# Moving two PSUM readings of the FFN's seven-product units earlier in ScalarE's order

## What was changed

The copy r = 0 of every unit after a run's first is put at the end of the unit before, ahead of that unit's last Silu (`q_silu(u, 0)`); before, only unit 1 had this. Since the old copy may then still be in use, the place of r = 0 alternates between `partial` and `acc`. For units from 2 on the copy r = 1 is put ahead of `q_hi(nxt, "g")`, the rounding of the next unit's weights; before, it came after.

```diff
             if u == 1:
                 do("q_read", u, 1)
                 do("q_read", u, 2)
-            else:
+            elif u == us[0]:
                 do("q_read", u, 0)
             if u > us[0]:
                 do("q_ahi", u - 1)
                 do("q_lo", u, "d")
                 do("q_alo", u - 1)
             if u == 0:
+                do("q_read", u, 1)
+            if not soon:
                 do("q_read", u, 1)
...
                 do("q_hi", nxt, "g")
                 do("q_lo", nxt, "g")
                 do("q_add", nxt, 1)
-            if not soon:
-                do("q_read", u, 1)
             if nxt is not None:
                 do("q_hi", nxt, 1)
...
                 do("q_hi", nxt, 3)
                 do("q_lo", nxt, 3)
-            if nxt == 1:
+            if nxt is not None:
                 do("q_read", nxt, 0)
             do("q_silu", u, 0)
...
-            return acc[:, 0:HALF] if (u, r) == (1, 0) else partial[:, r, :]
+            return acc[:, 0:HALF] if r == 0 and u % 2 else partial[:, r, :]
...
                     act.wait_ge(q_done, 7 * u + READS[r] + 1)
-                    if r == 0 and u == 2:
-                        act.wait_ge(q_out, 3)
-                    elif u and (r or u > 1):
-                        act.wait_ge(q_out, 3 * (u - 1) + (3, 2, 1, 2)[r])
+                    owner = u - (1 if r else 2)
+                    if owner >= 0:
+                        act.wait_ge(q_out, 3 * owner + (3, 2, 1, 2)[r])
                     elif not u:
                         wait_slot(act, groups_before[0] - 1)
```

## The computation

```python
def swiglu(h, w_up, w_down):
    gate, up = jnp.split(h @ w_up, 2, axis=-1)
    return (jax.nn.silu(gate) * up) @ w_down
# in trunk():
h = rmsnorm(x, norm_ffn[l]) * (1.0 + sc2) + sh2
x = x + g2 * swiglu(h, w_up[l], w_down[l])
```

## Baseline

| | before |
|---|---|
| time, median of 3 runs | 938.85 us (938.18 to 939.34) |
| profiled execution: time, span | 938.98 us, 937.1 us |
| PE busy, share of the span | 915.0 us, 98% |
| DVE, ACT, POOL busy | 674.0, 444.7, 107.9 us |
| granted TensorE clock, mean | 0.994 |
| first run of units | 596.98 to 663.26 us |
| second run of units | 723.2 to 852.1 us |
| 732.60 to 852.10 us: PE, DVE, ACT busy | 119.49, 107.23, 70.57 us of 119.50 |

### Profiler output for the unedited kernel

The page is one execution under the profiler, slowest core; times in us unless marked ns, Lnnn a source line. Parts: engine busy times, 40 slices in busy tenths (PEclk is TensorE's granted clock), DMA queues, the critical chain, the costliest instruction groups (busy, mean ns, idle before and its releaser), DMA issues.

```text
span 937.1 us, 22363 instructions
## 1 busy us (share of the span) xinstructions
PE 915.0 (98%) x9385; PEld 887.6 (95%) x9385; DVE 674.0 (72%) x1254; ACT 444.7 (47%) x824; POOL 107.9 (12%) x135
## 2 busy tenths in 40 slices
PE   5999999999999999999999999999999999999997
PEld 4899989998999999999999999999999999999997
DVE  4778879865577677487766888899334999994454
ACT  6687445424234554753223257456213666563223
POOL 0110011112020110100100002122001322220000
PEclk8999999999999999999999999999999999999998
DMA  9834234444333422325643332332323433323312
GB/s 346 273 81 144 60 99 117 125 115 118 112 108 105 130 80 69 102 68 182 186 143 91 91 90 72 87 91 81 92 86 105 113 111 92 92 79 98 89 51 96
DMA packets 146030, 104.80 MB, mean 112 GB/s; under 512 B 5153, under 2 KB 138855, under 8 KB 144779
## 3 DMA queue, kind: packets, MB, share of 16 engines
q1 hardware_dynamic: 138955, 79.16, 29.0%
q0 software_dynamic: 6352, 22.00, 7.8%
q10 hardware_dynamic: 624, 2.23, 0.7%
HBM read 100.06 MB, written 3.31 MB: 110 GB/s over the span
## 4 chain that ended last, share of the span: by engine, by line
PE 91%; ACT 3%; DVE 2%; issue 1%; DMA 1%; SPq 1%; DVEq 0%; ACTq 0%
PE G L2235 60%; PE G L2330 18%; PE R L2243 11%; PE R L2246 1%; DMA wada<-in_w_ada_s 1%; SPq L1120 1%; DVE sum_lo L1780 0%; DVE w_sum L1771 0%; ACT L1291 0%; ACT inp L1291 0%; ACT w_hi L1370 0%; ACT w_hi L1275 0%; DVE cy L1906 0%; DVE cy L1907 0%; DVE cy L1903 0%
## 5 line engine op out<-in xcount | busy, mean ns | idle before, releaser
L2235 PE MATMUL G<-h_hi,w_hi 128*128 128x272 f32 (+1 forms) x880 | 263.4, 299 | 0.2 <-DVE ff_shift L2181 0.2
L2235 PE MATMUL G<-h_lo,w_hi 128*128 128x272 f32 (+1 forms) x880 | 253.9, 289 | 0.0
L2235 PE MATMUL G<-h_hi,w_lo 128*128 128x272 f32 (+1 forms) x880 | 253.6, 288 | 0.0
L1664 DVE TENSOR_TENSOR w_lo<-raw,w_hi 128x1024 fp32r<-128x1024 f32 (+3 forms) x111 | 118.7, 1069 | 82.1 <-ACT w_hi L1275 81.0
L2235 PEld LDWEIGHTS G<-h_hi,w_hi 128*128 128x128 f32 x880 | 165.7, 188 | 3.3 <-DVE ff_shift L2181 0.4
L2235 PEld LDWEIGHTS G<-h_lo,w_hi 128*128 128x128 f32 x880 | 166.0, 189 | 0.3 <-issue 0.3
L2235 PEld LDWEIGHTS G<-h_hi,w_lo 128*128 128x128 f32 x880 | 165.8, 188 | 0.0
L1275 ACT ACTIVATE w_hi<-raw 128x1024 fp32r<-128x1024 f32 (+3 forms) x111 | 101.5, 914 | 113.8 <-PE G L2235 113.5
L2330 PE MATMUL G<-x_hi,sum_hi 128*128 128x272 f32 x288 | 83.7, 291 | 1.1 <-ACT partial L1388 1.1
L2330 PE MATMUL G<-x_hi,sum_lo 128*128 128x272 f32 x288 | 83.4, 290 | 0.0
L2330 PE MATMUL G<-x_lo,sum_hi 128*128 128x272 f32 x288 | 83.0, 288 | 0.0
(11 more groups left out here) (337 smaller groups left out, 2111.4 us busy)
## 6 DMA issues: line engine op xcount, KB each, us to landing
raw<-in_w_in SPq DMA_DIRECT2D x48, 512.0 KB, 4.1
raw<-in_w_up SPq DMA_DIRECT2D x44, 512.0 KB, 4.1
w_ada<-in_w_ada_t POOLq DMA_DIRECT2D x49, 256.0 KB, 3.0
wada<-in_w_ada_s SPq DMA_DIRECT2D x8, 1024.0 KB, 13.4
raw<-in_w_down SPq DMA_DIRECT2D x14, 384.0 KB, 3.4
raw<-in_w_down SPq DMA_DIRECT2D x16, 320.0 KB, 3.1
raw<-in_w_out SPq DMA_DIRECT2D x8, 512.0 KB, 4.0
w_ada_t<-in_w_ada_t POOLq DMA_DIRECT2D x15, 256.0 KB, 3.3
```

The lines of the kernel that those rows point to most:

```text
L1664: dve.tensor_tensor(lo, raw[:, i % RAW, 0:job.nk, 0:job.m], hi.bitcast(F32), ALU.subtract).then_inc(w_lo_done, 1)
L2235: ins = pe.matmul(out, w, x, start=(job.first and k == 0 and p == 0), stop=(job.last and k == job.nk - 1 and p == 2))
```

## Measured

Run time went up by 2.4%.

| | before | after |
|---|---|---|
| time, median of 5 runs | 938.85 us (938.18 to 939.34) | 960.64 us (959.73 to 963.75) |
| profiled execution: time, span | 938.98, 937.1 us | 960.13, 958.2 us |
| first run of units (0 to 5) | 596.98 to 663.26: 66.28 us | 595.72 to 666.11: 70.39 us |
| second run of units (6 to 17) | 723.20 to 852.10: 128.90 us | 726.04 to 873.14: 147.10 us |
| from one settled unit to the next | 10.72 us | 12.37 us |

The change makes the kernel 1.0237 times as long (95% interval 1.0218 to 1.0255). The two runs of units take 4.1 and 18.2 us more, together 22.3 us, while the median grew by 21.8. The stretch behind the units is the same (85.00 and 85.06 us), and so are the number of TensorE's matmuls in the second run (1010) and its clock. So the whole loss is waiting inside the units. A settled unit is one in the middle of a run; these repeat to within 0.02 us.

What follows compares the result with a forecast made beforehand. The prediction took TensorE to bound the units, with no room left. A loss of 8 to 23 us over 13 units, less about 1 us at unit 2, gave 938.85 + 17 = 956 us, with 944 to 964 us at 8 in 10.

Steps and rivals of the forecast that it cites:

- TensorE waits for copy 3 already, so a delay of the chain that leads to it delays TensorE: In settled units copy 3 ends at 764.67 us, product 6 starts at 764.77, 0.21 us behind the matmul before, not 0.125.
- The Silu starts 1.0 us later, and VectorE waits for it: A unit's last Silu, behind the next copy 0, starts near 757.6 instead of 756.58 us; VectorE's multiply waits for it.
- The chain recovers perhaps 0.4 of the 1.0 us: Between the late Silu and copy 3, perhaps 0.4 us of the 1.0 us delay is made up.
- 0.6 to 1.8 us a unit, of which up to 1.2 is GpSimd's collision: Product 6 comes 0.6 to 1.8 us later per unit; VectorE's sum, starting after GpSimd's, adds up to 1.2.
- The sum of 17 us: Net loss added to 938.85 us, from 8 to 23 us over 13 units and about 1 us back at unit 2.
- Copy 1 put ahead gains nothing there: Copy 1, put ahead of the rounding of weights, isn't waited for now, so moving it gains nothing.
- 13 units lose this: The loss concerns units 2 to 4 and 7 to 16, 8 to 23 us; a run's last has no next weights.
- About 1 us comes back at unit 2: At unit 2, where TensorE waits for copy 0 before the change, about 1 us is regained.
- The other side, 936 us: VectorE still behind product 0, Silu loses nothing; waits at copies 0 and 3 go, some 3 us; faster by over 0.2%: 0.1.

## Review

### Why the prediction was right, and which step missed

**The main cause.** A unit's seven products are numbered 0 to 6, its four copies 0 to 3. The copy of a unit's product 0 (copy 0) was put ahead of the last Silu of the unit before it. ScalarE runs in order, so that Silu now waits for the next unit's product 0. Through VectorE's multiply, weight splits and sums, and ScalarE's next rounding and copies, the delay reaches copy 3, the one that TensorE needs before its last product. TensorE then starts the next product 0 late, which holds the next Silu: the loss is paid in every unit. A settled unit grew from 10.72 to 12.37 us. The pieces of this lap add up to just that: 3.29 us from the last product's start to copy 0, 0.75 to the multiply, 5.75 to VectorE's sum, 1.57 to its rounding, 0.53 to copy 3 and 0.48 to the next unit's last product. With the copy of product 1 (copy 1) put back alone, the Silu's delay remained and the collision told of below did not: 11.51 us a unit, the kernel 12.1 us slower than the kernel before it ran beside (949.34 against 937.21 us). With copy 0 put back instead, a unit took 10.80 us and the kernel 943.74.

**The second half of the loss** is a collision. VectorE's sum ahead of copy 3 now starts 0.32 us after a sum of GpSimd's and takes 1.53 us instead of 0.68. With GpSimd's sum held back by one product, VectorE's took 0.68 us again, a unit 11.53 us, and the kernel was 11.2 us slower than the kernel before (948.43 against 937.21) instead of 21.8. The same edit in the kernel before made it slower (941.94 against 937.21 us), as there it only moved a collision to another operation; so it is no gain of its own, and what it undid after the change was the collision. The Trainium skill says in "SBUF — State Buffer", section "Who interferes with whom", that a VectorE instruction with two SBUF inputs contends with a GpSimd instruction that reads SBUF, and that the order of issue decides who waits. The traces agree: the same sum took 0.68 us when it started 0.13 us before GpSimd's, which then took 1.70 us instead of 1.29, and 1.53 us when it started 0.32 us after it. An operation with one PSUM operand that overlapped GpSimd's sum, started 0.03 us before it, stretched neither.

Step by step:

- *TensorE waits for copy 3 already, so a delay of the chain that leads to it delays TensorE.* Right. It was the step that mattered, as TensorE looked 99.99% busy in the stretch: 0.21 us between the starts of two matmuls instead of 0.125 was all that showed. Afterwards it was 1.85 us.
- *The Silu starts 1.0 us later, and VectorE waits for it.* Right in kind. VectorE's wait is 1.56 us after the change and 0.95 with copy 1 put back. It is longer where TensorE waits longer at its last product, as the next product 0 ends later by that; from one settled unit to the next it stays the same.
- *The chain recovers perhaps 0.4 of the 1.0 us.* Less came back: without the collision a unit is still 0.8 us longer, where this step gives 0.6.
- *0.6 to 1.8 us a unit, of which up to 1.2 is GpSimd's collision.* It was 1.65 us: 0.8 without the collision and 0.85 with it. The 1.2 came from no measured row, as the stretch read before the change was 0.90 us (1.59 against 0.69). The sum of 17 us, with 1 us given back, stands for some 1.4 us in each of 13 units, above the middle of the range without a reason, and still came out 5 us low.
- *Copy 1 put ahead gains nothing there.* This step missed, because it only asked for a gain. Copy 1 costs. With copy 0 alone ahead, TensorE lost 0.33 us ahead of product 3, waiting for copy 1. With copy 1 ahead as well it does not, so it comes to the end of product 4, for which GpSimd's sum waits, 0.44 us earlier, and GpSimd's sum starts before VectorE's. So the collision was forecast, but put down to copy 0's delay, which alone does not bring it about. The two parts cost more together (21.8 us) than one by one (12.1 and 6.5 us).
- *13 units lose this.* There were 14. Unit 6, the first of the second run, has no Silu before it and was left out, but copy 1 stands there ahead of three roundings, and TensorE waits 1.57 us at its last product. The same wait came with copy 1 alone ahead. There, too, VectorE's sum starts after GpSimd's and takes 1.65 us; with GpSimd's sum one product later the wait was 0.61 us.
- *About 1 us comes back at unit 2.* Right: unit 2's product 3 starts 26.73 us into the first run of units instead of 27.85. That is why this run grew by 4.1 us only, and not by 3 times 1.65.

The terms add up: 10 units of the second run at 1.65 us are 16.5, unit 6 is 1.7 (11.13 us from its start to its last product instead of 9.41), the first run 4.1, together 22.3 us against 21.8 measured.

The other side, 936 us, needed VectorE to be still behind when product 0 ends, so that the Silu loses nothing. It is so at unit 2 only, where the Silu waited another 0.59 us for VectorE behind copy 0; in settled units the Silu had started 0.72 us before product 0 ended.

### What to carry to other kernels

Moving a read earlier in an in-order queue also moves its wait ahead of everything behind it. Ask what stood there and whether it could run before the read's producer ended; here a Silu that could start 0.72 us before product 0 ended was held until after it, and VectorE then stood waiting for it for 0.95 us. Where such a loop closes through the engine that sets the time, the loss is paid at each lap (here 0.8 us). Where two engines hold each other up, small shifts of start decide who is stretched, so price the parts of a change together, not one by one. And look at the space between two starts, not at the busy share, to see whether the busiest engine is already waiting.

### What the runs showed that was not expected

TensorE's wait helped. With copy 1 late, TensorE lost 0.33 us ahead of product 3, but GpSimd's sum came 0.44 us later for it and fell behind VectorE's, and the unit was 0.86 us shorter (11.51 against 12.37 us). A shift of 0.45 us between the starts of two sums (0.13 us before against 0.32 us after) was worth more than its own size.
